# Gating the experts' rows on GpSimd and adding them into x1 in DRAM

### What does this kernel compute?

```python
# trunk_layer, after attention
shift1, scale1, gate1, shift2, scale2, gate2 = jnp.split(ada, N_MOD, axis=-1)  # one row per sequence
x = x + gate1 * ((ga * ua + gb * ub) @ w_out)             # the kernel's x1
h2 = rmsnorm(x, g_moe) * (1.0 + scale2) + shift2
x = x + gate2 * hier_moe(h2, w_rg, b_rg, w_re, b_re, w1, w3, w2)
# reference: y = rmsnorm(x, g_final); also returned: new keys, values, log forget gates
def hier_moe(h, ...):            # 16 experts in 4 groups, 2 experts chosen per row
    for e in range(N_EXPERTS):
        act = jax.nn.silu(tok @ w1[e]) * (tok @ w3[e])
        out = out + combine[:, e:e + 1] * (act @ w2[e])
```

### What was edited?

The gate row's number of each slot is worked out at the end of the tail (`grow`), and the nine gate rows are written to `grow_d`. In the experts stage GpSimd gathers for each slot tile the 128 gate rows by an indirect DMA, multiplies the output tile by them, and scatters the product with accumulation into `x1_d`, which has 128 spare rows for empty slots; `moe_d`, its zero writes in the attention stage, and the loads of gate rows and of x1 for the final stage are gone. ScalarE takes both halves of the output out of PSUM. The final stage loads one tensor instead of two and has no product and no sum.

```diff
-    x1_d = scratch("x1_d", (T, D))
+    x1_d = scratch("x1_d", (T + P, D))
-    moe_d = scratch("moe_d", (T + P, D))
+    grow_d = scratch("grow_d", (NB + 1, D))
...
-                        if 2 <= k < 2 + (TT + 1) // 2:
-                            for t in (2 * k - 4, 2 * k - 3):
-                                sp.dma_start(moe_d[t * P:(t + 1) * P, :], blank[:]).then_inc(blank_out, 16)
-                    sp.wait_ge(blank_out, 16 * (TT + 1))
+                            sp.dma_start(x1_d[T:T + P, :], blank[:]).then_inc(blank_out, 16)
+                    sp.wait_ge(blank_out, 16)
...
                     do(dve.tensor_tensor(share, col(1, 0), share, ALU.add))
+                    do(dve.scalar_tensor_tensor(te2[:], col(0, 1), float(P), te[:], ALU.mult, ALU.add))
+                    do(dve.tensor_scalar(te[:], te2[:], float(SEQ), None, ALU.is_ge))
+                    for b in range(1, NB):
+                        do(dve.scalar_tensor_tensor(te[:], te2[:], float(SEQ + b * NQ), te[:], ALU.is_ge, ALU.add))
+                    do(dve.tensor_copy(grow, te[:]))
...
+                gr = [sb(f"gr{j}", [P, D]) for j in range(2)]
...
+                    def gather_gate(n):
+                        if n >= 2:
+                            pool.wait_ge(y_gated, n - 1)
+                        pool.indirect_dma_start(gr[n % 2][:], None, grow_d, bass.IndirectOffsetOnAxis(ap=grow[:, n:n + 1], axis=0))\
+                            .then_inc(gr_in[n % 2], 16)
+
                     def add_rows(n):
-                        pool.wait_ge(y_act, n + 1)
-                        pool.wait_ge(y_dve, n + 1)
+                        pool.wait_ge(y_act, 2 * n + 2)
+                        pool.wait_ge(gr_in[n % 2], 16 * (n // 2 + 1))
+                        pool.tensor_tensor(yo[n % 2][:], yo[n % 2][:], gr[n % 2][:], ALU.mult).then_inc(y_gated, 1)
+                        pool.wait_ge(y_gated, n + 1)
                         if n:
                             pool.wait_ge(y_out, 16 * n)
-                        pool.indirect_dma_start(moe_d, bass.IndirectOffsetOnAxis(ap=dest[:, n:n + 1], axis=0), yo[n % 2][:], None,
+                        pool.indirect_dma_start(x1_d, bass.IndirectOffsetOnAxis(ap=dest[:, n:n + 1], axis=0), yo[n % 2][:], None,
                                                 compute_op=ALU.add).then_inc(y_out, 16)
...
                     gather(3)
+                    gather_gate(0)
+                    gather_gate(1)
                     for n in range(NT + 2):
                         if n + 4 < NT:
                             gather(n + 4)
                         if n >= 2:
                             add_rows(n - 2)
+                            if n < NT:
+                                gather_gate(n)
...
                     def take(n):
-                        act.wait_ge(down_done, 2 * n + 1)
                         if n >= 2:
                             act.wait_ge(y_out, 16 * (n - 1))
-                        act.activation(yo[n % 2][:, 0:512], G[:, 4, :], ACT.Copy).then_inc(y_act, 1)
+                        for c in range(2):
+                            act.wait_ge(down_done, 2 * n + 1 + c)
+                            act.activation(yo[n % 2][:, c * 512:(c + 1) * 512], G[:, 4 + c, :], ACT.Copy).then_inc(y_act, 1)
...
-                    def take(n):
-                        dve.wait_ge(down_done, 2 * n + 2)
-                        if n >= 2:
-                            dve.wait_ge(y_out, 16 * (n - 1))
-                        dve.tensor_copy(yo[n % 2][:, 512:1024], G[:, 5, :]).then_inc(y_dve, 1)
...
                     for t in range(TT):
-                        sp.dma_start(y[t][:], moe_d[t * P:(t + 1) * P, :]).then_inc(y_in[t], 16)
-                        if t >= EARLY:
-                            sp.dma_start(x1[t][:], x1_d[t * P:(t + 1) * P, :]).then_inc(x1_in[t], 16)
+                        sp.dma_start(x2[t][:], x1_d[t * P:(t + 1) * P, :]).then_inc(x2_in[t], 16)
...
                 @block.vector
                 def _(dve):
-                    def total(t):
...
-                        dve.tensor_tensor(y[t][:], y[t][:], g2[t // (TT - 1)][:], ALU.mult).then_inc(gated, 1)
...
-                        dve.tensor_tensor(x1[t][:], x1[t][:], y[t][:], ALU.add).then_inc(x2_ready, 1)
...
+                    dve.wait_ge(gf_in, 16)
+                    for t in range(TT):
                         dve.wait_ge(rooted, t + 1)
                         dve.reciprocal(ss[:, t:t + 1], ss[:, t:t + 1]).then_inc(inverted, 1)
                         dve.wait_ge(inverted, t + 1)
-                        dve.scalar_tensor_tensor(x1[t][:], x1[t][:], ss[:, t:t + 1], gf[:], ALU.mult, ALU.mult).then_inc(o_ready, 1)
+                        dve.scalar_tensor_tensor(x2[t][:], x2[t][:], ss[:, t:t + 1], gf[:], ALU.mult, ALU.mult).then_inc(o_ready, 1)
```

More of the change, by code:

```diff
@@ L29 @@
 MASKED = -1.0e30
-EARLY = 1
 LO = 32
@@ L1366, in __init__, with load @@
             def __init__(self):
-                self.x1 = [sb(f"x1_{j}", [P, D]) for j in range(EARLY)]
-                self.g2 = [sb(f"g2_{j}", [P, D]) for j in range(2)]
                 self.gf = sb("gf", [P, D])
[L1370 to L1382, removed]
+                self.gf_in = sem("last_gf_in")
+            def load(self, sp):
+                sp.dma_start(self.gf[:], g_final.rearrange("(a n) -> a n", a=1).to_broadcast([P, D])).then_inc(self.gf_in, 16)
         class First:
@@ L1414, in load_down, with stage_tail @@
                   .then_inc(self.d_in[n % 2], 16)
-        def stage_tail(mhi, mlo, gate_w, gate_b, gate_row, raw, tile_expert, tile_side, token, dest, share, whi, wlo, staged, first):
+        def stage_tail(mhi, mlo, gate_w, gate_b, gate_row, raw, tile_expert, tile_side, token, dest, share, grow, whi, wlo, staged, first):
             ctx = ExitStack()
@@ L1554, in _ @@
                             sp.wait_ge(gate_taken, 1)
-                            sp.dma_start(ada_d[5], gate_row).then_inc(gate_out, 16)
+                            sp.dma_start(grow_d, gate_row).then_inc(gate_out, 16)
                             sp.wait_ge(first.hg_in[0], 16)
@@ L1850, in _, with stage_experts @@
                     do(dve.tensor_tensor(share, col(1, 0), share, ALU.add))
-        def stage_experts(tile_expert, tile_side, tok, dest, share, first, last):
+                    do(dve.scalar_tensor_tensor(te2[:], col(0, 1), float(P), te[:], ALU.mult, ALU.add))
[3 more added lines that the diff above has]
+                    do(dve.tensor_copy(grow, te[:]))
+        def stage_experts(tile_expert, tile_side, tok, dest, share, grow, first, last):
             ctx = ExitStack()
@@ L1869, in stage_experts @@
                 yo = [sb(f"yo{j}", [P, D]) for j in range(2)]
+                gr = [sb(f"gr{j}", [P, D]) for j in range(2)]
+                gr_in = [sem(f"gr_in{j}") for j in range(2)]
                 hg_in = first.hg_in
@@ L1874, in stage_experts @@
                 names = ("g_turned", "g_hi", "g_lo", "u_hi", "u_lo", "d_hi", "d_lo", "up_done", "sg_ready", "gated", "a_ready",
-                         "a_turned", "a_hi", "a_lo", "down_done", "y_act", "y_dve")
+                         "a_turned", "a_hi", "a_lo", "down_done", "y_act", "y_gated")
                 (g_turned, g_hi, g_lo, u_hi, u_lo, d_hi, d_lo, up_done, sg_ready, gated, a_ready,
-                 a_turned, a_hi, a_lo, down_done, y_act, y_dve) = [sem("e_" + n) for n in names]
+                 a_turned, a_hi, a_lo, down_done, y_act, y_gated) = [sem("e_" + n) for n in names]
                 block = ctx.enter_context(nc.Block())
@@ L1914, in _ @@
                             load_up(n + 3, 1)
-                        if n >= 16:
-                            last.load(sp, n - 16)
+                        if n == 16:
+                            last.load(sp)
                 @block.gpsimd
@@ L1978, in mm_down @@
                         if n:
-                            pe.wait_ge(y_act, n)
-                            pe.wait_ge(y_dve, n)
+                            pe.wait_ge(y_act, 2 * n)
                         for c in range(2):
@@ L2102, in _ @@
                             low_act(n - 1)
-                        if n >= 2:
-                            take(n - 2)
                         if 1 <= n <= NT:
@@ L2119, in stage_final @@
                 sb, sem = holder(ctx, "final")
-                y = [sb(f"y{t}", [P, D]) for t in range(TT)]
-                x1 = last.x1 + [sb(f"x1{t}", [P, D]) for t in range(EARLY, TT)]
-                g2, gf, g2_in, gf_in = last.g2, last.gf, last.g2_in, last.gf_in
+                x2 = [sb(f"x2{t}", [P, D]) for t in range(TT)]
+                gf, gf_in = last.gf, last.gf_in
                 sqd = sb("sqd", [P, D])
                 ss = sb("ss", [P, TT])
[L2125 to L2128, removed]
+                x2_in = [sem(f"x2_in{t}") for t in range(TT)]
```

(25 more changed lines are left out.)

### What does the profiler show before the change?

One profiled execution on the slowest core, in us unless ns is written; L12 is line 12 of the kernel. 1 busy time (PEld: TensorE's weight loads), 2 busy tenths in 40 slices (PEclk: granted clock), 3 DMA queues, 4 the chain that ended last, 5 costly groups with the idle time before them and its releaser, 6 DMA issues. The chain is left out here.

```text
span 1658.8 us, 23288 instructions
## 1 busy us (share of the span) xinstructions
PE 1493.2 (90%) x8603; PEld 1314.7 (79%) x8603; DVE 924.9 (56%) x1182; ACT 748.5 (45%) x1075; POOL 170.5 (10%) x126
## 2 busy tenths in 40 slices
PE   5999999999999979888999989879986998999950
PEld 3689899999999978777899989868845876888730
DVE  7622112223324228888766634442255998999948
ACT  8622011223233226777666621131114876777723
POOL 0000000000000010000000001211101324333320
PEclk9999999999999989999999989989987999999985
DMA  8365444457676648666677334444346899999538
GB/s 296 91 157 185 126 139 140 151 170 221 196 209 201 171 133 216 147 158 151 153 177 178 77 103 140 140 167 153 114 170 211 247 335 300 274 284 273 102 54 326
DMA packets 231898, 300.03 MB, mean 181 GB/s; under 512 B 86333, under 2 KB 171429, under 8 KB 231778
## 3 DMA queue, kind: packets, MB, share of 16 engines
q1 hardware_dynamic: 222282, 263.94, 53.2%
q0 software_dynamic: 9504, 34.61, 8.8%
HBM read 264.16 MB, written 87.81 MB: 212 GB/s over the span
## 5 line engine op out<-in xcount | busy, mean ns | idle before, releaser
L748 PE MATMUL G<-hhi,proj_whi 128*128 128x384 f32 x768 | 177.8, 339 | 0.0
L748 PE MATMUL G<-hhi,proj_wlo 128*128 128x384 f32 x768 | 175.5, 336 | 0.0
L748 PE MATMUL G<-hlo,proj_whi 128*128 128x384 f32 x768 | 175.5, 336 | 0.0
L2064 DVE TENSOR_TENSOR experts_ulo<-plain,experts_uhi 128x2048 fp32r<-128x2048 f32 (+1 forms) x68 | 151.2, 2226 | 23.0 <-ACT experts_uhi L2007 20.9
L1101 PE MATMUL G<-items_WT,items_vt 128*128 128x128 f32 x1152 | 151.6, 277 | 1.6 <-DMA items_vc<-in_cache_sb_v_dram 1.6
L1101 PEld LDWEIGHTS G<-items_WT,items_vt 128*128 128x128 f32 x1152 | 142.3, 192 | 2.4 <-DMA items_vc<-in_cache_sb_v_dram 1.8
L748 PEld LDWEIGHTS G<-hhi,proj_whi 128*128 128x128 f32 x768 | 135.8, 188 | 2.3 <-DVE proj_wlo L828 1.9
L748 PEld LDWEIGHTS G<-hlo,proj_whi 128*128 128x128 f32 x768 | 137.5, 188 | 0.0
L748 PEld LDWEIGHTS G<-hhi,proj_wlo 128*128 128x128 f32 x768 | 137.5, 188 | 0.0
L2007 ACT ACTIVATE experts_uhi<-plain 128x2048 fp32r (+1 forms) x68 | 126.4, 1864 | 22.9 <-PEq L80 12.8
L1963 PE MATMUL G<-experts_uhi,experts_ghi 128*128 128x512 f32 x264 | 109.6, 415 | 8.5 <-DVE experts_glo L2069 7.8
(11 more groups left out here) (319 smaller groups left out, 3000.6 us busy)
## 6 DMA issues: line engine op xcount, KB each, us to landing
plain<-in_w_dram SPq DMA_DIRECT2D x132, 512.0 KB
plain<-in_w_dram SPq DMA_DIRECT2D x33, 1024.0 KB
proj_wraw<-in_w_ada_dram SPq DMA_DIRECT2D x24, 512.0 KB
proj_wraw<-in_w_in_dram SPq DMA_DIRECT2D x20, 512.0 KB
qkhi_d<-proj_ohi SPq DMA_DIRECT2D x16, 576.0 KB, 2.8
qklo_d<-proj_olo SPq DMA_DIRECT2D x16, 576.0 KB, 3.0
gate_d<-proj_full SPq DMA_DIRECT2D x16, 576.0 KB, 3.5
merge_sg<-gate_d SPq DMA_DIRECT2D x16, 576.0 KB, 6.6
```

Of the source, the lines that this page charges most:

```text
L748: m = pe.matmul(G[:, g + c, 0:CH], w[r][:, k, :], a[:, k, c * CH:(c + 1) * CH], start=k == 0 and q == 0, stop=k == KD - 1 and q == 2)
L2064: dve.tensor_tensor(half(ulo[j], c)[:, part, :], raw_up(side[n], c)[:, part, :], half(uhi[j], c)[:, part, :].bitcast(F32), ALU.subtract).t ...
```

### How fast was the old version?

| | |
|---|---|
| time, median of 3 runs | 1662.44 us (1660.18 to 1665.24) |
| the profiled execution: its own time, its span | 1660.53 us, 1658.8 us |
| mean granted TensorE clock | 0.957 |
| busy share PE, DVE, ACT, POOL | 90%, 56%, 45%, 10% |
| experts stage, by the timeline: first split of weights on VectorE to last scatter's issue | 1258.87 to 1603.12 us |
| final stage: first load's issue to the end of the span | 1615.66 to 1658.8 us |
| DMA of the indirect transfers (software queue) in the span | 34.61 MB, 8.8% of 16 engines |

### What was expected?

VectorE, with TensorE close behind, was taken to bound the experts stage, and VectorE's chain, then ScalarE, the final stage. -3 + 2 + 8 - 17 = -10 us, a little less for unforeseen waits: 1654 us, range 1641 to 1675.

### Did it help?

The edit cost 1.6% of the run time.

The changed kernel takes 1687.61 us, the median of four runs (1686.66 to 1690.91), against 1662.01 us for the kernel before: a ratio of 1.0156 with a 95% interval of 1.0138 to 1.0175. It is 26 us slower, where 8 us faster was forecast. The profiled execution took 1688.18 us, its span is 1686.4 us, and the mean granted TensorE clock is 0.961 (0.957 before), so the clock is not the cause.

A forecast was written before the change was run, and what follows sets the result against it.

The forecast's parts named there:

- GpSimd's idle time: Experts stage: GpSimd already waits 133.8 us for preceding scatters, so it has time for a product of about 2.4 us.
- VectorE relieved of half the copy out of PSUM: Experts stage: frees 22.5 us of VectorE, but TensorE is right behind and ScalarE precedes the weight split; 3 us gained.
- The gathers of gate rows: Experts stage: 33 added gathers of 512 KB on the indirect queue lengthen landings where DMA share exceeds one; 8 us lost.
- The product's end: End of the experts stage: only the last slot tile's GpSimd product can show, about 2 us lost.
- The final stage: Final stage: VectorE's chain loses gate and add, ScalarE then sets the pace near 1.55 us; 17 us gained in all.
- gate and add: Final stage, VectorE: their removal shrinks eight intervals by about 2.3 us, 18 us, and saves the first tile about 2.5.
- allowance for the loads: Final stage: the loads, now half as many, may set the pace for part of it, so only 17 us is taken.
- a chain of scatters: Experts stage: each scatter waits for the one before; 45 us added against 20 saved, about 1687 us; slower overall 0.26.

### Why was the prediction wrong?

The main cause of the slower kernel is the product on GpSimd, which holds up VectorE, the engine that sets the pace of the 33 slot tiles. The forecast counted GpSimd's idle time, found it ample, and charged the product 2 us at the end. With the product cut to one of 1024 columns and all else of the change kept, the kernel took 1664.3 us in place of 1687.6, and the subtraction of the down weights went from 3.91 us back to 2.28 us. A product of the same size put alone into the kernel before, on data that nothing reads, raised it from 1663.0 to 1701.2 us in a single run. The step that failed is that one: the forecast took work on an idle engine to be hidden and put the product at nothing inside the slot tiles, where it cost 23.5 us. GpSimd was idle, but its product and VectorE's subtractions with two SBUF inputs do not run side by side: a subtraction that began inside the product took 4.17 us in place of 2.28, while one with an input in PSUM kept its 0.42 us there. And VectorE had little time to lose (69.08 of 70 us busy before the change, where no weights came late): the product kept it busy for 56.5 us more, of which 23.9 showed in the slot tiles. The Trainium skill names this contention in GPSIMD Engine Reference, 1. Specifications: GpSimd's SBUF interfaces are "Shared with VectorE", with contention for VectorE instructions with two SBUF inputs or in a two-port mode. This case's trace agrees for two SBUF inputs; no run here shows a two-port mode.

Point by point, in the terms of the forecast's sum:

- VectorE relieved of half the copy out of PSUM, forecast -3 us: with this part alone the slot tiles took 1.5 us more and the kernel 1666.3 us in place of 1663.0. The copy's 22.5 us were not gained: VectorE's idle time before its weight split rose from 23.0 to 39.2 us. The reason given for a small gain, that ScalarE stands ahead of that split, is shown for 2.5 us of this; for the rest the profile shows no wait.
- The gathers of gate rows, forecast +8 us through later landings: 13.1 to 13.6 us in the slot tiles. The landings that count seem to be those of the weights, and not of the scatters: with 31 of 33 gathers left out, ScalarE's waits for weights fell from 17.6 to 3.4 us, and the time from 1687.6 to 1677.5 us. By the starts of VectorE's subtractions for the gathered rows (`experts_glo`), two successive tiles of the changed kernel took 17.0 and 13.9 us and several others 11.4 to 11.8 us, while without those gathers nearly every tile took 10.8 us. The kernel before had two such late tiles too, 15.1 and 13.5 us, among others of 9.5 to 10.9 us.
- The product's end, forecast +2 us: the gap between the last matmul and the final stage grew from 14.9 to 19.2 us, by 4.3 us. With the product cut to one column it was 15.9 us, so the product accounts for 3.3 of it: the right mechanism, and more than half as much again.
- The final stage, forecast -17 us: 15.5 us less. The forecast worked out 20.5 us for gate and add and took off 3.5 for the loads. Up to the last scale the stage became 20.4 us shorter, so no allowance for the loads was needed; but 4.9 us came back behind it: the output's stores, which now follow one another every 1.40 us, took a median of 8.1 us to land, for 4.1 before, and the span ends when the last has landed. The scale on VectorE, 1.40 us a tile, sets the pace; ScalarE, put at 1.55 us, takes 1.37.
- The way to a slower kernel that the forecast named, a chain of scatters landing late with about 1687 us, has the measured number but not its cause. The scatter's wait for the scatter before it fell from 133.8 to 12.9 us, and the waits view shows none of ScalarE's copies out of PSUM held by a scatter; the figure agrees by chance.

The sum in measured terms: +23.5 for the product in the slot tiles, +13.5 for the gathers, +1.5 for ScalarE's second half, +4.3 between the last matmul and the final stage, -15.5 in the final stage and +0.3 ahead of the slot tiles, 27.6 us of span.

What stays open: why the product, met half-way, sometimes stops and sometimes lets the subtraction wait longer than the product lasts (only the mean of it was needed here), and whether late weights are all that the gathers cost.

### What carries over to other kernels?

Before work is moved to GpSimd, ask what VectorE does at that moment, and not only whether GpSimd is idle: in this case an elementwise operation there cost VectorE about the time for which it met an instruction that reads two tensors from SBUF (1.89 us for 2.02 us of overlap), and nothing that shows when one of the two lies in PSUM. Of the 56.5 us for which VectorE was kept busy longer the kernel paid 23.9; the rest fell into VectorE's idle time. If VectorE is the full engine, the product belongs elsewhere, or in a moment when VectorE works from PSUM; neither was tried here. And an added transfer, where the DMA share is already near one (0.89 to 1.07 here before the change), is to be priced by the loads that it makes late, and not only by its own landing.

### What did the runs show of the hardware?

Neither engine always goes first. The tile view of the changed kernel gives, for the subtraction of the down weights, for the product and for the subtraction with one input in PSUM, the shortest, median and longest time in ns:

```profile
L2087 DVE TENSOR_TENSOR experts_dlo<-plain,experts_dhi x33: 2280/4161/5173, 1276.6 to 1634.2; 128x2048 fp32r<-128x2048 f32 x33
...
L1927 POOL TENSOR_TENSOR experts_yo<-experts_yo,experts_gr x33: 2400/2596/4495, 1286.3 to 1640.3; 128x1024 f32<-128x1024 f32 x33
...
L2092 DVE TENSOR_TENSOR experts_alo<-TB,experts_ahi x33: 417/419/425, 1276.3 to 1633.9; 128x256 fp32r<-128x256 f32 x33
```

In 21 of 33 tiles the product was first and the subtraction of the down weights took 4.14 to 4.17 us; in the same 21 the short subtraction with an input in PSUM (256 columns) lay wholly inside the product and kept its time. In six the subtraction was first and kept 2.28 us, and the product took 3.84 to 4.50 us (all but the two where nothing followed closely held the next subtraction to 3.7 to 4.2 us as well). In five the subtraction began 0.6 us ahead, the product still ran in its shortest 2.4 us, and the subtraction took 5.16 to 5.17 us: longer than both one after the other. The remaining tile met no product. With the product cut to one column, the tile view has for it:

```profile
L1927 POOL TENSOR_TENSOR experts_yo<-experts_yo,experts_gr x33: 186/1884/2302, 1289.7 to 1618.3; 128x1 f32<-128x1 f32 x33
```

It took a mean of 1.79 us, though the last one, which met no VectorE instruction, took 0.19 us: the rest is waiting. It did not lengthen the subtraction (2.281 us). So what VectorE lost went with the product's length, and what GpSimd lost with that of VectorE's instruction.
